# The per-layer projection inside the attention, the embedding inside the experts' program, and the order q, k, v

## What was changed

The transposes and the projection of p move into the attention: units 0 and 1 carry a transposed tile each, units 2 to 9 one tile of the projection each. Its unscaled result goes to a scratch in memory and comes back in the last program; its root mean square is kept in on-chip memory. The embedding's remainder joins the experts' program and its separate program disappears. The last value step signals each of the six banks singly, VectorE adds and normalises block by block, and the transposes take over the banks in that order. The gate weights are loaded and split at the end of the value sweep, and the result is stored in sixteen pieces instead of eight. The projections of the mixer go in the order q, k, v, with the copies of v on ScalarE behind the SiLU and the squares of k.

```diff
-    for name, ready in (("q", "qk_roped"), ("v", "v_ready"), ("k", "qk_roped")):
+    for name, ready in (("q", "qk_roped"), ("k", "qk_roped"), ("v", "v_ready")):
...
+        if i < PC:
+            out += [(("pT", i), "pT_ready", i + 1)]
+        elif i < PC + 2 * TB:
+            out += [(("e", i - PC), "e_ready", 2 * (i - PC) + 2)]
...
-    def __init__(self, psum, tiles, sems, done):
-        self.psum, self.sems, self.done = psum, sems, done
+    def __init__(self, psum, tiles, sems, done, order=range(8), skip=0):
+        self.psum, self.sems, self.done, self.order, self.skip = psum, sems, done, list(order), skip
...
-        return self.psum[:, self.index[name] % self.n, :]
+        return self.psum[:, self.order[self.index[name] % self.n], :]
...
-        eng.wait_ge(self.done, self.index[name] + 1)
+        eng.wait_ge(self.done, self.index[name] + 1 - self.skip)
...
+            for n in range(2):
                 weights.load(sp, N_IN + n, io["w_out"][n])
+            sp.wait_ge(weights.used[1], N_IN // 2)
+            sp.dma_start(pin[:, :, :], io["p"].rearrange("(t p) d -> p t d", p=P)).then_inc(sem["p_loaded"], 16)
+            sp.dma_start(wp[:, :, :], io["w_ple"].rearrange("p (c n) -> p c n", c=PC)).then_inc(sem["wp_loaded"], 16)
+            for n in range(2, 4):
+                weights.load(sp, N_IN + n, io["w_out"][n])
+            for t in range(TB):
+                sp.wait_ge(sem["e_ready"], 4 * (t + 1))
+                sp.dma_start(e_dram[t], e[:, t, :]).then_inc(sem["e_stored"], 16)
...
-                    project(n, "qvk"[(n - 4) // 2], n % 2, t)
+                    project(n, "qkv"[(n - 4) // 2], n % 2, t)
...
+                if i < PC:
+                    pe.wait_ge(sem["p_loaded"], 16)
+                    out = bank.take(pe, "pT", i)
+                    for t in range(TB):
+                        last = pe.transpose(out[:, t * P:(t + 1) * P], pin[:, t, i * P:(i + 1) * P], ident)
+                    tile_done(last)
+                elif i < PC + 2 * TB:
+                    t, half = (i - PC) // 2, (i - PC) % 2
+                    pe.wait_ge(sem["wp_loaded"], 16)
+                    pe.wait_ge(sem["pT_ready"], PC)
+                    out = bank.take(pe, "e", i - PC)
+                    for c in range(PC):
+                        last = pe.matmul(out, pT[:, c, t * P:(t + 1) * P], wp[:, c, half * 512:(half + 1) * 512], start=(c == 0), stop=(c == PC - 1))
+                    tile_done(last)
...
-            for i in range(2 * TB):
-                src = bank.filled(act, "v", i)[:, 0:256]
-                half, t = i // TB, i % TB
-                me.did(act.copy(v[:, t, half * 256:(half + 1) * 256], src), sem["v_ready"])
             for c in range(XBC_C):
...
             for i in range(2 * TB, 4 * TB):
                 square_qk(i)
+            for i in range(2 * TB):
+                src = bank.filled(act, "v", i)[:, 0:256]
+                half, t = i // TB, i % TB
+                me.did(act.copy(v[:, t, half * 256:(half + 1) * 256], src), sem["v_ready"])
...
+                j = i - 1
+                if 0 <= j < PC:
+                    me.did(act.copy(pT[:, j, :], bank.filled(act, "pT", j)), sem["pT_ready"])
+                elif PC <= j < PC + 2 * TB:
+                    j -= PC
+                    src = bank.filled(act, "e", j)
+                    me.did(act.copy(e[:, j // 2, (j % 2) * 512:(j % 2) * 512 + 512], src), sem["e_ready"])
+                    if j:
+                        act.wait_ge(sem["e_ready"], 2 * j)
+                    me.did(act.activation(e_junk, src, ACT.Square, accum_out=ssq[:, 24 + j:25 + j]), sem["e_ready"])
...
-            me.did(act.activation(rootq[:, 0:24], msq[:, 0:24], ACT.Sqrt), sem["fin_root"])
+            me.did(act.activation(rootq[:, 0:28], msq[:, 0:28], ACT.Sqrt), sem["fin_root"])
+            act.wait_ge(sem["e_stored"], 16 * TB)
...
+            dve.wait_ge(sem["e_ready"], 4 * TB)
+            step(dve.tensor_reduce(msq[:, 24:28], ssq[:, 24:32].rearrange("p (t a) -> p t a", a=2), AX.X, ALU.add))
+            step(dve.tensor_scalar(msq[:, 24:28], msq[:, 24:28], 1.0 / D, EPS, ALU.mult, ALU.add))
...
+        tiles = [(("v", b), "h_added", 1 if b < 2 else b) for b in range(8)]
+        tiles += [(("nT", c), "nT_ready", c + 1) for c in range(DC)]
+        tiles += [(("g", i), "gate_ready", i + 1) for i in range(4 * TB)]
+        bank = Banks(psum, tiles, sem, sem["pe_tile"], order=(4, 5, 2, 3, 6, 7, 0, 1), skip=8)
...
+            for n in range(2):
+                g_weights.load(sp, n, io["w_gate"][n])
+            sp.dma_start(e[:, :, :], e_dram.rearrange("t p d -> p t d")).then_inc(sem["e_loaded"], 16)
+            sp.dma_start(gain[:, :], io["ple_gain"]).then_inc(sem["gain_loaded"], 16)
+            for n in range(2, 4):
+                g_weights.load(sp, n, io["w_gate"][n])
+            for i in range(4 * TB):
+                n, t = i // TB, i % TB
+                sp.wait_ge(sem["added"], i + 1)
+                sp.dma_start(out[t * P:(t + 1) * P, n * 256:(n + 1) * 256], h[:, t, n * 256:(n + 1) * 256]).then_inc(sem["stored"], 16)
...
+            g_weights.cut_one(pool, 0)
+            for par in range(2):
+                pool.wait_ge(wlo_ready[par], turns // 2)
+            for n in range(1, 4):
+                g_weights.cut_one(pool, n)
...
-                    last.then_inc(tile_used[s], 1)
+                        if final and s == UR - 1:
+                            last.then_inc(sem["out_done"], 1)
+                    if not (final and s == UR - 1):
+                        last.then_inc(tile_used[s], 1)
...
+            turn_blocks(pe, bank, "nT", sem["xn_ready"], 1, lambda t, c: xn[:, t, c * P:(c + 1) * P], ident)
+            for n in range(4):
+                w = g_weights.ready(pe, n)
+                for t in range(TB):
+                    out_ = bank.take(pe, "g", n * TB + t)[:, 0:256]
+                    last = product(pe, out_, lambda part, d: nT[part][:, d, t * P:(t + 1) * P], lambda part, d: w[part][:, d, :],
+                                   made=(sem["nT_ready"], 0) if n == t == 0 else None)
+                    last.then_inc(sem["pe_tile"], 1)
+                pe.drain().then_inc(g_weights.used[n % 2], 1)
...
+            def root_of(t):
+                act.wait_ge(sem["ms_ready"], t + 1)
+                act.activation(st[:, 2, t, 0:1], st[:, 1, t, 0:1], ACT.Sqrt).then_inc(sem["root_ready"], 1)
+            for t in range(TB):
+                for half in range(2):
+                    act.wait_ge(h_added, 1 if t == 0 else 2 * t + half)
+                    cs = slice(half * 512, (half + 1) * 512)
+                    act.activation(xn[:, t, cs], h[:, t, cs], ACT.Square, accum_out=st[:, 0, t, half:half + 1]).then_inc(sem["sq_ready"], 1)
+                root_of(t)
+            for c in range(DC):
+                src = bank.filled(act, "nT", c)
+                act.activation(nT_hi[:, c, :], src, ACT.Copy, scale=col(cols, C_GATE + c)).then_inc(sem["high_ready"], 1)
+            for i in range(4 * TB):
+                src = bank.filled(act, "g", i)[:, 0:256]
+                act.activation(gate[:, i, :], src, ACT.Sigmoid).then_inc(sem["gate_ready"], 1)
...
+            def normalise(t):
+                dve.wait_ge(sem["sq_ready"], 2 * t + 2)
+                step(dve.tensor_reduce(st[:, 0, t, 0:1], st[:, 0, t, :], AX.X, ALU.add))
+                step(dve.tensor_scalar(st[:, 1, t, 0:1], st[:, 0, t, 0:1], 1.0 / D, EPS, ALU.mult, ALU.add), sem["ms_ready"])
+                dve.wait_ge(sem["root_ready"], t + 1)
+                step(dve.reciprocal(st[:, 3, t, 0:1], st[:, 2, t, 0:1]))
+                me.did(dve.tensor_scalar(xn[:, t, :], h[:, t, :], st[:, 3, t, 0:1], None, ALU.mult), sem["xn_ready"])
...
             dve.wait_ge(h0_loaded, 16)
             dve.wait_ge(vrow_added[UR - 1], turns)
             dve.tensor_tensor(h[:, 0, :], h[:, 0, :], hn_dot, ALU.add).then_inc(h_added, 1)
-            dve.wait_ge(tile_used[UR - 1], 2 * turns)
+            normalise(0)
             dve.wait_ge(h_loaded, 16 * (TB - 1))
-            for o in range(OUTS):
-                hv = h[:, 1 + o // 2, (o % 2) * 512:(o % 2) * 512 + 512]
-                dve.tensor_tensor(hv, hv, outs[o], ALU.add).then_inc(h_added, 1)
...
+            for t in range(1, TB):
+                for half in range(2):
+                    o = 2 * (t - 1) + half
+                    dve.wait_ge(sem["out_done"], o + 1)
+                    hv = h[:, t, half * 512:(half + 1) * 512]
+                    dve.tensor_tensor(hv, hv, outs[o], ALU.add).then_inc(h_added, 1)
+                if t > 1:
+                    normalise(t - 1)
+            normalise(TB - 1)
...
+                cs = slice(n * 256, (n + 1) * 256)
+                step(dve.scalar_tensor_tensor(e[:, t, cs], e[:, t, cs], col(e_rstd, t), gain[:, cs], ALU.mult, ALU.mult))
+                step(dve.tensor_tensor(gate[:, i, :], gate[:, i, :], e[:, t, cs], ALU.mult))
```

(180 more changed lines are left out.)

10 lines of the change are left out of this document (3 added, 7 removed).

## The program it belongs to

```python
n = rms_norm(h, norm_mix_g)
z, xbc, dt_raw, q, k, v = split(n @ w_in)
y_ssd  = ssd_mixer(z, xbc, dt_raw, ...)          # conv, SiLU, chunked scan
y_diff = diff_attention(q, k, v, positions, ...) # QK norm, rotary, 4 heads x 4 query blocks
h = h + concat(y_ssd, y_diff) @ w_out
h = h + peer_ffn(rms_norm(h, norm_ffn_g), ...)   # 128 keys x 128 keys of experts, top 16, 8 heads
e = rms_norm(p @ ple_proj, ple_norm_g)           # p: 512 x 256, needs nothing of h
gate = sigmoid(rms_norm(h, ple_gate_norm_g) @ ple_gate_w)
h = h + gate * e
```

## Where the time went without the edit

| what | value |
|---|---|
| measured time, median of 3 | 1718.88 us (1718.48 to 1722.49) |
| the profiled execution | 1714.87 us, span 1713.1 us |
| TensorE busy | 1608.8 us (94% of the span) |
| VectorE busy | 1193.8 us (70%) |
| GpSimd busy | 1076.2 us (63%) |
| ScalarE busy | 611.2 us (36%) |
| mean granted TensorE clock | 0.977 |

### Profiler output for the unedited kernel

One profiled execution on the slowest core, in us unless ns is written; L12 is line 12 of the kernel. 1 busy time (PEld: TensorE's weight loads), 2 busy tenths in 40 slices (PEclk: granted clock), 3 DMA queues, 4 the chain that ended last, 5 costly groups with the idle time before them and its releaser, 6 DMA issues. The chain is left out here.

```text
span 1713.1 us, 26108 instructions
## 1 busy us (share of the span) xinstructions
PE 1608.8 (94%) x9069; PEld 1451.7 (85%) x9069; DVE 1193.8 (70%) x2515; ACT 611.2 (36%) x893; POOL 1076.2 (63%) x542
## 2 busy tenths in 40 slices
PE   6997967999799998999999999799999999999978
PEld 5797936977799998999999999777888888888758
DVE  6577485300879999959999994567677777576645
ACT  2122363201233332355555554323233333333251
POOL 4453021453368785866666665777989989887623
PEclk9998979999999999999999999899999999999989
DMA  5222011320369887869999998999999999999531
GB/s 192 77 75 75 1 50 65 148 74 25 121 200 301 288 288 230 286 212 318 347 337 343 332 357 298 319 325 350 360 355 361 370 358 352 358 339 368 202 148 50
DMA packets 169825, 413.55 MB, mean 241 GB/s; under 512 B 12832, under 2 KB 95392, under 8 KB 164512
## 3 DMA queue, kind: packets, MB, share of 16 engines
q1 hardware_dynamic: 131168, 253.33, 42.1%
q0 software_dynamic: 36864, 134.23, 22.3%
q10 hardware_dynamic: 1728, 25.17, 3.7%
HBM read 358.15 MB, written 54.53 MB: 241 GB/s over the span
## 5 line engine op out<-in xcount | busy, mean ns | idle before, releaser
L1049 POOL TENSOR_TENSOR s_lo<-s_raw,s_hi 128x1024 fp32r<-128x1024 f32 x224 | 537.7, 2402 | 225.4 <-ACT s_hi L1163 221.9
L1094 PE MATMUL s_psum<-hn_hi,s_hi 128*128 128x384 f32 x1024 | 349.8, 342 | 20.1 <-POOL s_lo L1049 20.1
L1163 ACT CAST s_hi<-s_raw 128x1024 fp32r<-128x1024 f32 x256 | 266.6, 1047 | 235.4 <-PE s_psum L1140 133.0
L1094 PE MATMUL s_psum<-hn_lo,s_hi 128*128 128x384 f32 x1024 | 344.8, 337 | 0.0
L1094 PE MATMUL s_psum<-hn_hi,s_lo 128*128 128x384 f32 x1024 | 344.5, 336 | 0.0
L1140 PE MATMUL s_psum<-s_hi,s_whi 128*128 128x512 f32 x768 | 300.0, 391 | 12.6 <-DVE s_wlo L1395 9.7
L1140 PE MATMUL s_psum<-s_hi,s_wlo 128*128 128x512 f32 x768 | 299.3, 390 | 0.0
L1140 PE MATMUL s_psum<-s_lo,s_whi 128*128 128x512 f32 x768 | 299.3, 390 | 0.0
L1083 POOL DMA_INDIRECT s_gtile<-in_v_t,s_v_row x128 | 219.8, 1717 | 25.0 <-issue 23.3
L1094 PEld LDWEIGHTS s_psum<-hn_hi,s_hi 128*128 128x128 f32 x1024 | 194.4, 190 | 22.8 <-POOL s_lo L1049 22.5
L144 POOL TENSOR_SCALAR m_w_hi<-m_w_raw 128x2048 fp32r<-128x2048 f32 x24 | 46.2, 1927 | 236.3 <-PEq L514 85.8
(11 more groups left out here) (292 smaller groups left out, 2794.7 us busy)
## 6 DMA issues: line engine op xcount, KB each, us to landing
s_raw<-in_u_t SPq DMA_DIRECT2D x128, 512.0 KB, 5.1
s_raw<-in_v_t SPq DMA_DIRECT2D x128, 512.0 KB, 7.2
act_scratch<-s_acts SPq DMA_DIRECT2D x128, 192.0 KB
gate_scratch<-s_gtile ACTq DMA_DIRECT2D x12, 2048.0 KB, 10.3
scores<-act_scratch SPq DMA_DIRECT2D x32, 768.0 KB, 7.2
scores<-gate_scratch SPq DMA_DIRECT2D x32, 768.0 KB, 10.1
m_w_raw<-in_w_in SPq DMA_DIRECT2D x12, 1024.0 KB, 4.8
m_w_raw<-in_w_q SPq DMA_DIRECT2D x8, 1024.0 KB, 4.8
```

The costliest lines, as they stand in the source:

```text
L1049: pool.tensor_tensor(lo[:, s, :], raw[:, s, :], hi[:, s, :].bitcast(F32), ALU.subtract).then_inc(lo_ready[s], 1)
L1094: last = pe.matmul(psU[:, s % 2, :], uu[:, s, d * P:(d + 1) * P], hh[:, d, P:T], start=(n == 0 and d == 0), stop=(n == 2 and d == DC - 1))
L1163: act.copy(hi[:, s, :], raw[:, s, :]).then_inc(hi_ready[s], 1)
```

## Expected

The prediction saw no single bound, with the change acting in three places: -23 us between experts and embedding, +5 in attention, -1 from the order q, k, v, together -19 us; forecast 1700 us, 80% range 1692 to 1709.

## Measured

The kernel needs nearly the same time, 0.47% less.

| | before | after |
|---|---|---|
| measured time, median of 15 | 1719.82 us (1718.02 to 1723.23) | 1712.37 us (1703.41 to 1717.19) |
| ratio | | 0.9953, 95% interval 0.9940 to 0.9965 |
| execution whose trace is read | 1714.87 us, span 1713.1 us | 1703.41 us, span 1701.3 us |

The kernel became faster by 7.45 us in the medians, where 19 us were forecast. In a second series of 6 executions its median was 1709.06 us against 1721.79 us (ratio 0.9929, 0.9904 to 0.9955), a gain of 12.7 us. Over all 21 executions its median is 1710.7 us. It scatters over 16 us, where the 37 timed executions of the kernel before scatter over 7 us.

The account below looks back on a forecast made before the run.

Parts of the forecast that it names:

- 23 us gained at the seam: Between experts and embedding: first gate matmul moves from 1658.96 to near 1634 us, 25 us off, counted as 23.
- 5 us given back in attention: In attention: moved tiles add ScalarE and TensorE work, units needing up to 2.7 and over 3 us; 5 us lost.
- 1 us gained by projecting k ahead of v: In the mixer: VectorE's 8.92 us idle before k shrinks some 4 us, v's 2.9 us come behind; 1 us gained.
- this chain: Behind the value matmuls: VectorE adds what is left (3 us), normalises two row blocks (1.6 us each), then the split.
- The half clock at the seam: Before the first gate matmul: an idle TensorE may restart at half clock, so 23 us counted instead of 25.
- The banks' single handover: At the end of the value matmuls: only the last rows' chain stays behind them, with 3 us of adds left.
- the mean of 3 us: In attention: 16 units fill 48 us, 3 us each, the pace against which the moved work was weighed.

## Review

### Why the prediction was wrong

The forecast was a sum: 23 us gained at the seam between the last value matmul of the experts and the first gate matmul, 5 us given back in attention, 1 us gained by projecting k ahead of v, together 19 us. The kernel gained 7.45 us in the medians (12.7 us in a second series). The direction was right, and the seam was rightly named as the place of the gain; the steps that missed all made the forecast too good.

- **Main cause of the gain: the seam.** It fell from 33.1 to 13.0 us in the first pair of traces and from 31.6 to 13.9 us in the second, 18 to 20 us. In the trace before, the stretch behind the value matmuls held the projection of p (17.0 us) and, ahead of it, 8.0 us from the end of the bank adds, with a barrier and the load and the transposes of p. Both are gone from there.
- **Main cause of what is missing in it: the order of VectorE's work.** It was said that the first gate matmul would come 8 us after the last value matmul, with another 2 us set aside for TensorE at half clock. The failed step is that this chain was started at the banks: adds of 3 us and two normalisations of 1.6 us. In fact block 0, whose sum waits for the last gathered row, stands ahead of all banks, and its sum and normalisation took 5.7 us (1628.92 to 1634.59), with 1.34 us of squares and a 1.28 us table load in them. So no add ran under the value matmuls. The 13.0 us were 0.7 us until the first bank, 8.6 us for six adds and three normalisations (which took 1.6 us each, as estimated), and 3.8 us for the last transposes and the split. From the sum of block 0 to the first gate matmul it took 17.1 to 18.0 us in five traces, while block 0 was summed between 5.0 us ahead and 0.2 us behind the end of the value matmuls. With the last four rows left out, block 0 was summed 13.6 us ahead of that end, four of the six adds began under the value matmuls, the seam was 8.0 us, and the median was 1704.4 us instead of 1709 to 1712. The Trainium skill, page "ScalarE: Activation LUTs", section "What ACT_TABLE_LOAD costs", states about 1283 ns for a table load; the trace agrees with 1.28 us.
- **The half clock at the seam** came as feared: the granted clock was 0.50 from 1639 to 1645 us. From the last normalised row to the first gate matmul it took 3.8 us, against 2.5 us with the last four rows left out, where the clock was 1.00 from 1641 to 1645 us and fell only behind that. The gate products themselves did not become slower.
- **The banks' single handover** was taken as part of the gain. With VectorE waiting for all six first, the median was 1711.99 us against 1709.06 us and 1712.37 us, and the seam 13.7 us. It is worth nothing as long as VectorE reaches the first bank after the last value matmul; what it is worth where VectorE comes earlier was not measured by itself.
- **New contention, not in the forecast.** Of the data for the last stage 4.5 MB are now requested while the last rows are gathered. The last row landed 8.5 and 9.7 us after its issue; it took 5.3 and 5.5 us in the kernel before, and 5.6 us in the changed kernel with these loads issued behind it. Before, VectorE had 4.85 and 3.68 us of idle time ahead of the bank adds, which would hide such a delay; now a later row makes the seam longer. What the contention alone costs is not shown by a median: with the loads issued later the median was 1713.77 us, because the split of the gate weights then held up VectorE.
- **Attention: 5 us given back was forecast, 8 us came.** Its stretch grew from 50.2 to 58.3 us, and without the projection it was 50.6 us. The step missed is the pace: TensorE needs 3.4 us for a unit with a tile at full clock, without a gap, where VectorE had paced most of the later units at 2.1 to 2.7 us; the forecast had taken the mean of 3 us for all of them. VectorE's waits for scores grew from 0.3 to 7.0 us; 2.05 us of them stand behind the first tile, which took 3.72 us at half clock. A further 1.3 us came at the end of attention, where the granted clock was 0.50 from 270 to 272 us and had been 1.00 before the change.
- **The order q, k, v: 1 us gained was forecast, nothing that can be measured came.** VectorE's wait ahead of k fell from 8.96 to 4.37 us as forecast. But v's products then stand behind the rotary, and the scan starts 0.9 us later. What its full clock gives back (1.00 in its first 6 us, against 0.57 before the change) puts the start of attention 1.6 us earlier; at the start of the experts 0.1 to 0.5 us are left. With the old order in the changed kernel the median was 1711.64 us, with an interval of about 3 us to either side, which cannot tell 1 us from nothing.
- **Traces and medians.** The traces give 20.1 - 8.0 - 0.3 = 11.8 us, and 13.2 us for the second pair; the medians gave 7.45 and 12.7 us. The first traces of both kernels caught a score sweep of 638 us, all later ones 644.5 us or more, in the kernel before too, so it is no effect of the change. The changed kernel's scatter is wider. The seam, of 13.0 and 13.9 us in its own two traces, took 15.4 us in an execution of 1712.5 us with the old order and 17.6 us in one without the projection, both with the tail unchanged. This goes with the time at which block 0 was summed, which moved by 5.1 us against the end of the value matmuls. The last row's landing took 8.5 to 9.7 us in all of them, so most of the 5 us comes from when GpSimd issued that row, 10.7 to 14.9 us ahead of that end. Why it did so is open. That explains 5 us of a scatter of 16 us; the rest, and the slowest executions (up to 1718.4 us, none of which was traced), stay open too.

### What to carry to other kernels

Ahead of splitting a wait into single signals, look where the waiting engine is in its own program at that time: if it arrives after the last signal, the split brings nothing, and the work in front of it is what has to move. Work moved into a stage that another engine paces is free only up to the difference of the two paces, unit by unit; a mean busy share over the stage, with half clock in it, does not show that. Where a join has slack, count what the change will put into the slack, since a late transfer that cost nothing before becomes visible once the join is tight.

### What the runs showed of the hardware

In the changed kernel with its loads for the last stage issued behind the last gathered row, a VectorE normalisation of 128x1024 that otherwise takes 0.75 us took 4.90 us when it began 0.15 us behind a GpSimd tensor_tensor of 4.50 us, and ended 0.55 us behind it. The Trainium skill, page "SBUF — State Buffer", section "Who interferes with whom", states that VectorE in its two-port modes contends with GpSimd for a shared port pair, which the first to issue holds for its whole instruction while the other is blocked; the trace agrees. This is why loading the gate weights later gained 3 to 4 us for the last row and lost 6 us in VectorE's chain (23.4 us from the sum of block 0 to the first gate matmul, instead of 17.1 to 18.0): three normalisations took 1.54, 1.77 and 4.90 us.

The last gathered row landed 5.3 to 5.6 us after its issue without the loads for the last stage beside it, and 8.5 to 9.7 us with them.

The score sweep of the same program took 638 us or 644.5 to 644.8 us. Most of the difference lies 120 to 160 us into it, where VectorE runs the retrieval; there GpSimd waited up to 6.2 us for a VectorE dot product in the longer sweep and up to 2.6 us in the shorter one. What decides between the two was not tested.
